# Last stage of a hybrid trunk step: residual additions on VectorE, root operations in two groups, results into the gathered rows' buffers

**Profile.** How to read it: one execution, slowest core, us unless ns; L and a number is a source line. 1 busy time by engine, 2 the same in 40 slices (tenths; PEclk the granted TensorE clock), 3 DMA queues, 4 the chain that set the end, 5 groups by cost and what they waited for, 6 DMA issues and landing times.

```text
span 788.3 us, 8253 instructions
## 1 busy us (share of the span) xinstructions
PE 640.2 (81%) x3237; PEld 496.1 (63%) x3237; DVE 520.7 (66%) x665; ACT 331.7 (42%) x425; POOL 143.0 (18%) x91
## 2 busy tenths in 40 slices
PE   1779999999899789997799999462699999997300
PEld 0278789989655456564678888352588888886200
DVE  1571989999988758654632202656699888893297
ACT  4132233331023525664453010462378778884232
POOL 0020000049920000000223331000222111110262
PEclk9979999999999859998999999785699999998755
DMA  7945569752020200001506300581399999994352
GB/s 302 399 162 225 202 216 419 258 167 109 9 68 2 105 1 1 1 1 27 187 0 191 113 0 1 216 350 50 115 357 421 419 420 419 419 420 158 108 211 107
DMA packets 44943, 144.96 MB, mean 184 GB/s; under 512 B 7264, under 2 KB 16068, under 8 KB 37480
## 3 DMA queue, kind: packets, MB, share of 16 engines
q1 hardware_dynamic: 34568, 114.14, 37.8%
q0 software_dynamic: 5472, 20.45, 6.8%
q10 hardware_dynamic: 4864, 9.84, 3.2%
HBM read 124.33 MB, written 20.09 MB: 183 GB/s over the span
## 4 chain that ended last, share of the span: by engine, by line
PE 51%; DVE 24%; DMA 12%; ACT 7%; issue 3%; POOL 1%; ACTq 1%; SPq 0%; DVEq 0%; POOLq 0%
PE ps L543 8%; PE ps L545 8%; PE ps L544 8%; DMA m_raw<-in_moe_w_gate_dram 7%; DVE cy L1346 4%; PE ps L610 4%; DMA raw<-in_w_ada_dram 3%; PE ps L683 3%; DVE gu_lo L1688 2%; PE ps L794 2%; PE ps L797 2%; PE ps L796 2%; DVE w_lo L1304 2%; DVE dn L1476 2%; PE ps L525 1%
## 5 line engine op out<-in xcount | busy, mean ns | idle before, releaser
L1346 DVE SCALAR_TENSOR_TENSOR cy<-cu,tapw,cy 128x655 f32<-128x655 f32 x120 | 113.9, 949 | 3.6
L1688 DVE TENSOR_TENSOR gu_lo<-m_raw,gu_hi 128x2048 fp32r<-128x2048 f32 x34 | 77.6, 2290 | 16.5 <-ACT gu_hi L1069 16.5
L1069 ACT ACTIVATE gu_hi<-m_raw 128x2048 fp32r<-128x2048 f32 x34 | 64.8, 1914 | 16.3 <-DMA m_raw<-in_moe_w_gate_dram 15.6
L543 PE MATMUL ps<-w_hi,mix 128*128 128x512 f32 x160 | 63.1, 394 | 4.3 <-DVE mix L1490 4.3
L1232 POOL TENSOR_TENSOR w_lo<-raw,w_hi 128x2048 fp32r<-128x2048 f32 x7 | 32.2, 4594 | 188.0 <-ACT w_hi L1026 188.0
L565 PE MATMUL ps<-hT,w_hi 128*128 128x320 f32 x192 | 60.1, 321 | 3.9 <-DVE hT L1327 3.9
L545 PE MATMUL ps<-w_hi,mix 128*128 128x512 f32 x160 | 62.7, 392 | 0.0
L544 PE MATMUL ps<-w_lo,mix 128*128 128x512 f32 x160 | 62.7, 392 | 0.0
L796 PEld LDWEIGHTS ps<-gu_lo,xt_h 128*128 128x128 f32 x272 | 52.8, 194 | 12.0
L1235 POOL DMA_INDIRECT xg<-h_rows,idx x17 | 26.2, 1539 | 187.1 <-PE ps L784 111.3
L566 PE MATMUL ps<-hT,w_hi 128*128 128x320 f32 x192 | 59.1, 316 | 0.0
(11 more groups left out here) (314 smaller groups left out, 1453.1 us busy)
## 6 DMA issues: line engine op xcount, KB each, us to landing
raw<-in_w_ada_dram SPq DMA_DIRECT2D x24, 1024.0 KB, 8.3
m_raw<-in_moe_w_gate_dram SPq DMA_DIRECT2D x17, 1024.0 KB, 10.7
m_raw<-in_moe_w_up_dram SPq DMA_DIRECT2D x17, 1024.0 KB, 13.5
m_raw<-in_moe_w_down_dram SPq DMA_DIRECT2D x17, 1024.0 KB, 15.1
raw<-in_w_in_dram SPq DMA_DIRECT2D x11, 1024.0 KB, 8.1
y_rows<-ys ACTq DMA_DIRECT2D x17, 512.0 KB, 8.7
raw<-in_w_out_dram SPq DMA_DIRECT2D x8, 1024.0 KB, 5.6
y_rows<-pool_u POOLq DMA_DIRECT2D x1, 5120.0 KB, 27.2
```

Of the source, the lines that this page charges most:

```text
L543: pe.matmul(out, wh, mh, start=first, stop=False)
L1069: act.activation(gu_hi[q][:, :, u * FF:(u + 1) * FF], m_raw[3 * s + u][:, :].rearrange("p (k n) -> p k n", k=KB), ACT.Copy).then_inc((g_hi ...
L1346: ins = dve.scalar_tensor_tensor(out=cy[:, blk, :], in0=cu[:, blk, i:i + CY], scalar=w, in1=cy[:, blk, :], op0=MUL, op1=ADD)
L1688: dve.tensor_tensor(gu_lo[s][u][:, :, :], m_raw[3 * s + u][:, :].rearrange("p (k n) -> p k n", k=KB), gu_hi[q][:, :, u * FF:(u + 1) * FF]. ...
```

**Old kernel.**

| | us |
|---|---|
| median of three runs | 789.17 (787.88 to 792.22) |
| profiled execution, its own time | 790.14 |
| its span in the profile | 788.3 |
| VectorE busy, whole span | 520.7 (66%) |
| GpSimd's five residual additions | 12.9 |
| start of the first gather of the last stage | 741.58 |

**Reference program.**

```python
def rms_norm(x, g):
    xf = x.astype(jnp.float32)
    y = xf * lax.rsqrt(jnp.mean(xf * xf, axis=-1, keepdims=True) + EPS)
    return (y * g.astype(jnp.float32)).astype(x.dtype)

def trunk(x, cond, p, ctx_k_all, ctx_v_all, rope):
...
        hffn = rms_norm(x, p['norm_ffn'][l]) * (1 + sc2) + sh2
        x = x + g2 * hier_moe(hffn, l, p)
...
    return rms_norm(x, p['final_norm']), ks, vs
```

**Modification.** GpSimd's residual addition becomes the third operation of `combine` on VectorE. The variances, roots and refinements of tiles 0 to 2 are made by one operation each on three columns, and those of tiles 3 and 4 on two. The normed tile is written over `yb[t]`, whose rows have been read by then, so that each tile has a buffer of its own and no store has to end before a buffer is written again. VectorE combines four tiles, makes the first variances, combines the fifth, and then finishes.

```diff
-    yo = [at(f"yo{s}", [D], R2 + 4096 * s) for s in range(2)]
...
-            sp.dma_start(y_sample[0, t * P:(t + 1) * P, :] if t < LT else y_prompt[0], yo[t % 2][:, :]).then_inc(tile_moved[t], 16)
+            sp.dma_start(y_sample[0, t * P:(t + 1) * P, :] if t < LT else y_prompt[0], yb[t][:, :]).then_inc(tile_moved[t], 16)
...
+        def roots(n, b):
+            act.wait_ge(var_made, 3 + n)
+            act.activation(rs_x[:, 3 * n:b], var_x[:, 3 * n:b], ACT.Sqrt).then_inc(rs_raw, 1)
...
             act.activation(ysq[t % 2][:, :], x[:, t, :], ACT.Square, accum_out=ss[:, t:t + 1]).then_inc(sq_made, 1)
-            act.wait_ge(var_made, 3 + t)
-            act.activation(rs_x[:, t:t + 1], var_x[:, t:t + 1], ACT.Sqrt).then_inc(rs_raw, 1)
+            if t == 2:
+                roots(0, 3)
+        roots(1, TT)
...
-        for t in range(TT):
-            pool.wait_ge(y_made, t + 1)
-            pool.tensor_tensor(x[:, t, :], x[:, t, :], ya[t][:, :], ADD).then_inc(x3_made, 1)
...
-            dve.tensor_tensor(ya[t][:, :], ya[t][:, :], g2t[:, cnd, :], MUL).then_inc(y_made, 1)
+            link(dve.tensor_tensor(ya[t][:, :], ya[t][:, :], g2t[:, cnd, :], MUL))
+            dve.tensor_tensor(x[:, t, :], x[:, t, :], ya[t][:, :], ADD).then_inc(x3_made, 1)
+
+        def variances(n, b):
+            dve.wait_ge(sq_made, 2 * TT + b)
+            dve.tensor_scalar(var_x[:, 3 * n:b], ss[:, 3 * n:b], 1.0 / D, EPS, MUL, ADD).then_inc(var_made, 1)
+
+        def factors(n, b):
+            dve.wait_ge(rs_raw, 3 + n)
+            refine(rs_x[:, 3 * n:b], var_x[:, 3 * n:b], nw[:, 3 * n:b])
 
         def finish(t):
-            col = slice(t, t + 1)
-            dve.wait_ge(sq_made, 2 * TT + t + 1)
-            dve.tensor_scalar(var_x[:, col], ss[:, col], 1.0 / D, EPS, MUL, ADD).then_inc(var_made, 1)
-            dve.wait_ge(rs_raw, 3 + t)
-            refine(rs_x[:, col], var_x[:, col], nw[:, col])
-            if t >= 2:
-                dve.wait_ge(tile_moved[t - 2], 48)
-            dve.scalar_tensor_tensor(out=yo[t % 2][:, :], in0=x[:, t, :], scalar=rs_x[:, col], in1=fint[:, :], op0=MUL, op1=MUL).then_inc(yo_made, 1)
-
-        combine(0)
-        combine(1)
-        for t in range(TT):
-            if t + 2 < TT:
-                combine(t + 2)
-            finish(t)
+            dve.scalar_tensor_tensor(out=yb[t][:, :], in0=x[:, t, :], scalar=rs_x[:, t:t + 1], in1=fint[:, :], op0=MUL, op1=MUL).then_inc(yo_made, 1)
+
+        for t in range(4):
+            combine(t)
+        variances(0, 3)
+        combine(4)
+        factors(0, 3)
+        finish(0)
+        finish(1)
+        variances(1, TT)
+        finish(2)
+        factors(1, TT)
+        finish(3)
+        finish(4)
```

More of the change, by code:

```diff
@@ L268, in build @@
     ya_in = [sem(f"ya_in{t}") for t in range(TT)]
-    ya_scaled, y_made, x3_made, yo_made = sems("ya_scaled y_made x3_made yo_made")
+    ya_scaled, x3_made, yo_made = sems("ya_scaled x3_made yo_made")
     wa = w_ada[0].rearrange("(k p) n -> p k n", p=P)
```

**Estimate beforehand.** VectorE was taken to set the end of the last stage. Holding 9.3, refinements 3.9 and a gap of 1.0, less 6.1 for additions, save 8.1 us: 789.2 - 8.1 gives about 781.1 us, range 778.8 to 784.8.

**After the run.** New time over old: 0.989, so faster.

The changed kernel takes 781.66 us (median of four runs, 779.05 to 782.18) against 789.1 us for the kernel before (median of four): the ratio is 0.989, with a 95% interval of 0.9864 to 0.9915. It is faster by about 1%: the ratio makes it 8.7 us, the two medians lie 7.4 us apart. The profiled execution took 782.18 us with a span of 780.3 us (790.14 and 788.3 before).

A forecast was written before the change was run, and what follows sets the result against it.

The forecast's parts named there:

- VectorE sets the end of the last stage: Last stage: VectorE works with few gaps from 749.24 us to its last output; the span ends 3.3 us later.
- 0.2 had been allowed: End of the last stage: the last stores come 1.25 us apart and may overlap, counted as 0.2 us lost.
- VectorE's queue takes 27.5 us: Last stage: combinations 18.9 us, two refinements, five outputs, variances and semaphores, without waits; last output ends at 776.7, not 784.96.
- held by 9.3 us in all: Last stage before: two big operations and the small square ran slow beside GpSimd's additions, about 9.3 us over five tiles.
- the gap of 1.0 ahead of the second tile: Last stage before: a gap ahead of the second tile, counted as 1.0 us saved.
- Three refinements less save 3.9 us: Last stage, roots: three refinements with their round trips to ScalarE fall away, giving 3.9 us.
- VectorE without a gap could hold back GpSimd's gathers until there is no gain: Last stage: descriptor writing held back, fifth tile 12 us late, time near 789 us; same time given 0.06.
- The forecast of 8.1 us less: Whole kernel: 8.1 us saved, from 789.2 to about 781.1 us; faster given 0.92.

**Why the prediction was right.**

**The main cause.** The kernel became faster because GpSimd's additions no longer hold VectorE, which sets the end of the last stage, and because grouped roots shorten its own queue. From its first combination (adding the second expert's weighted rows) to the end of its last output VectorE took 35.72 us before and 26.77 after; this length is called the stretch.

With the additions moved alone the stretch was 31.58 us; with everything but the additions it was 32.00. So the move is worth 4.1 us by itself and 5.2 on top of the rest, and the rest (grouped roots, order, a buffer per tile) is worth 3.7 us by itself and 4.8 on top of the move. The move is worth 1.1 us more on top of the rest because with grouped roots the additions on GpSimd held VectorE by 10.4 us instead of 9.3. Adding five unneeded GpSimd additions to the changed kernel lengthened the stretch by 7.9 us and took the time back to 788.52 us, a ratio of 0.9986 (0.9964 to 1.0008) to the kernel before.

**Step by step.** What the prediction said, in short, and what was measured:

- *VectorE sets the end of the last stage, and the span ends 3.3 us behind its last output.* It held: the tail was 3.34 us before and 3.41 after. The five stores, issued in quick succession at the end, cost 0.07 us more, where 0.2 had been allowed.
- *Rebuilt from its operations, VectorE's queue takes 27.5 us and nothing interrupts it.* Right, 0.7 us too long: it took 26.77, without a wait. Five combinations with their additions took 18.57 us (18.9 forecast, though the parts given for it, 1.32 + 1.3 + 1.2 us a tile, make 19.1), the two refinements of the roots' reciprocals 1.99 (1.9), the outputs 6.07 (6.25), and variances and semaphores 0.14 instead of 0.4: the next operation, which does not depend on the variance, starts 0.07 us after it.
- *Operations beside GpSimd's additions were held by 9.3 us in all.* The run with the additions moved alone bears this out: 35.72 less 9.3 of holding, less the gap of 1.0 ahead of the second tile, plus 6.1 of additions is 31.5, and 31.58 was measured.
- *Three refinements less save 3.9 us.* This term was too small: with the additions already on VectorE the grouping took the stretch from 31.58 to 26.77 us, 4.8 us. From variance to output VectorE takes 1.39 us per tile where roots are made singly, with 0.27 us of waiting for ScalarE. Three times that is 4.2. The two refinements that stay lose their wait as well, since other work stands there: 1.07 us each, which gives the other 0.6.
- *VectorE without a gap could hold back GpSimd's gathers until there is no gain.* It did not come to that. In the changed kernel one issue took 1.45 us and the last one 0.96; the fifth tile was scaled at 760.83 and wanted at 765.05 us, 4.2 us of slack. The second tile was closer, with 0.58 us.

The forecast of 8.1 us less, a ratio of 0.990, lies inside the measured interval (0.9864 to 0.9915). That the time came out within 0.6 us of 781.1 is in part luck: the stretch was 0.7 us shorter than forecast and began 0.88 us later, so that the two misses cancelled, and single runs of the changed kernel lie between 779.05 and 782.18 us. The method that worked was to rebuild the queue of the one engine that sets the end from undisturbed durations, and to take the difference between an operation's mean and its shortest as time in which it was held.

**How the hold works.** In the kernel before, a GpSimd addition from 761.93 to 764.28 us let a one-input reciprocal pass in 0.16 us and kept a 128x1 square, otherwise 0.16 us, until 764.30. Beside another addition a combination that takes 1.28 us alone took 3.30. The engines took turns rather than sharing: GpSimd's additions, 2.35 us each when alone, cost VectorE 1.75 to 2.03 us each, 9.3 us for the five, where five additions of its own cost 6.1. So GpSimd's apparent help cost VectorE more than the work would have.

The Trainium skill (SBUF — State Buffer, section "Who interferes with whom") says that a VectorE instruction with two SBUF inputs contends with a GpSimd instruction that reads SBUF, and calls the shared ports over which they contend an exclusive lock. The traces agree: 3.30 us instead of 1.28 for the combination, and for the square an end 0.02 us after GpSimd's.

The same section of the Trainium skill lets some one-input operations, `tensor_scalar` among them, contend as well where they use both ports. With everything but the additions changed, a one-input variance on three columns, 0.16 us when alone, took 2.31 us beside a GpSimd addition, which agrees; the mode itself is not to be seen in a trace.

A GpSimd operation that reads no tile leaves VectorE alone in one place of the trace of the kernel before, where it fills a tile with a constant:

```profile
253.60 2.77 DVE L1346 SCALAR_TENSOR_TENSOR cy<-cu,tapw,cy 128x655 f32<-128x655 f32 x3
254.76 0.74 POOL L1226 MEMSET v<- 128x768 f32 x1 [32.20 <-PE ps L611]
```

The three two-input operations around it take 2.77 us, as three of the same line do at 228.49 us, where GpSimd is idle.

**What stays open.** No experiment was made with GpSimd operations that read no tile; the place just shown is read from a trace only. The order of the combinations and the grouping of the roots were not separated from each other; of the 4.8 us that they and the buffers bring together on top of the move, 2.55 are lost again when the outputs go back to two buffers.

**What to carry to other kernels.**

GpSimd's additions of tiles were not free for VectorE: where VectorE sets the end, compare the mean of its operations with their shortest, and if the long ones stand beside GpSimd operations, an addition of 1.2 us on VectorE can be cheaper than one of 2.35 us on GpSimd. Small dependent operations per tile (variance, root, refinement) cost the same on three columns as on one (0.16 us), so group them where the data is ready in time. When grouping lets outputs come in a row, give each its own buffer, or waits of 1.5 and 0.9 us for the stores take half of it back.

**What was not expected of the hardware.**

An indirect transfer's issue on GpSimd, 0.95 us as a rule, waits behind a VectorE operation that is already running and reads two tiles in SBUF, the memory that both engines work in. In the last stage issues that began 1.13, 0.63 and 0.19 us before a combination ended took 1.95, 1.45 and 1.01 us: about the time left less 0.13 us, on top of 0.95.

Plain subtractions in the expert stages of the kernel before show when it happens:

```profile
580.10 2.28 DVE L1688 TENSOR_TENSOR gu_lo<-m_raw,gu_hi 128x2048 fp32r<-128x2048 f32 x1
580.65 2.55 POOL L1235 DMA_INDIRECT xg<-h_rows,idx  x1 [8.05 <-PE ps L784]
...
708.20 1.23 DVE L1694 TENSOR_TENSOR xt_l<-ps,xt_h 128x1024 fp32r<-128x1024 f32 x1
708.48 0.98 POOL L1255 DMA_INDIRECT xg<-h_rows,idxc  x1
```

The first issue began 1.73 us before a subtraction of two SBUF tiles ended and took 2.55 us, which is the same sum. The second began 0.95 us before the end of a subtraction that takes one of its tiles from `ps`, the matmul results in PSUM, and took 0.98 us instead of the 1.77 of that sum. The multiplications and additions of the last stage tell nothing here, since the issues began only 0.13 to 0.15 us before one of them ended. That the place of the second tile makes the difference was not tried by an edit. The held issues cost nothing in the last stage of the changed kernel, where no gathered tile came late.
